# Experts' head: expert 2's loads behind the first two gathers, x turned ahead of the rows' weights, one-hot rows in two parts

## The diff under test

Ahead of expert 2's loads SyncE waits for both buffers of gathered x. The one-hot rows of each choice are made in two instructions (tiles 0 to 4, then 5 to 8), and the sum of the list waits for each part. TensorE turns slot 0's x before the small matmul that spreads the rows' weights. VectorE copies the weights' list after `copy_in(0)`, then unloads x, and takes the spread weights after that; VectorE and ScalarE read the registers of slot 1's place only after `copy_in(0)`.

```diff
+        HALF = 5
...
+                if e == RING - 2:
+                    for b in range(2):
+                        sp.wait_ge(x_loaded[b], 16)
                 if e == RING - 1:
                     sp.wait_ge(S["weights_listed"], 1)
...
-                    if i == 0:
-                        pe.wait_ge(S["hot"], k + 1)
+                    if i in (0, HALF):
+                        pe.wait_ge(S["hot"], 2 * k + (i > 0) + 1)
...
             sum_list(ps[4], tile_w).then_inc(S["weights_summed"], 1)
-            pe.wait_ge(S["weights_out"], 1)
-            nc.tensor.matmul(ps[5][:, 0:SLOTS], listing_w[:], pick[0:3 * LIST, 0:SLOTS], start=True, stop=True).then_inc(S["weights_listed"], 1)
...
             turn(0)
+            pe.wait_ge(S["weights_out"], 1)
+            nc.tensor.matmul(ps[5][:, 0:SLOTS], listing_w[:], pick[0:3 * LIST, 0:SLOTS], start=True, stop=True).then_inc(S["weights_listed"], 1)
             pe.wait_ge(S["in_copied_dve"], 1)
...
-            now, after = place_of(0), place_of(1)
+            now = place_of(0)
             copy_in(0, now)
+            after = place_of(1)
...
-                nc.vector.tensor_tensor(row_hot[:, k], place.unsqueeze(1).broadcast_to([P, NT, P]), wide(at[:, 0, k], P), ALU.is_equal).then_inc(S["hot"], 1)
+                for lo, hi in ((0, HALF), (HALF, NT)):
+                    nc.vector.tensor_tensor(row_hot[:, k, lo:hi], place.unsqueeze(1).broadcast_to([P, hi - lo, P]),
+                                            at[:, 0, k, lo:hi].unsqueeze(2).broadcast_to([P, hi - lo, P]), ALU.is_equal).then_inc(S["hot"], 1)
...
-            first, second = place_of(0), place_of(1)
+            first = place_of(0)
             copy_in(0, first)
-            weights_of_rows()
+            dve.wait_ge(S["weights_summed"], 1)
+            nc.vector.tensor_copy(listing_w[:], ps[4][0:3 * LIST, 0:P]).then_inc(S["weights_out"], 1)
             unload(0)
+            dve.wait_ge(S["weights_listed"], 1)
+            nc.vector.tensor_copy(g.row_w, ps[5][:, 0:SLOTS]).then_inc(S["rows_weighed"], 1)
+            second = place_of(1)
             copy_in(1, second)
             dve.wait_ge(g.gains_loaded, 32)
```

More of the change, by code:

```diff
@@ L3489, in _ @@
             nc.vector.tensor_scalar(g.free_at[:], tiles_i[:, 0], 126, None, ALU.bitwise_and).then_inc(S["free_known"], 1)
[L3491 to L3495, removed]
             dve.wait_ge(S["owners_known"], 1)
```

## The computation

```python
p_group = jax.nn.softmax(g_logits, axis=-1)
g_sel = jnp.argmax(g_logits, axis=-1)
in_group = jnp.take_along_axis(e_logits, g_sel[:, None, None], axis=1)[:, 0]
top_v, top_i = lax.top_k(in_group, TOP_K)                      # TOP_K = 2
w = jnp.take_along_axis(p_group, g_sel[:, None], axis=1) * jax.nn.softmax(top_v, axis=-1)
...
for e in range(N_EXPERTS):
    he = jax.nn.silu(hf @ p['w_exp_gate'][e]) * (hf @ p['w_exp_up'][e])
    out = out + combine[:, e:e + 1] * (he @ p['w_exp_down'][e])
x = x + g2 * out                                               # g2: the gains; then the final RMSNorm
```

## Where the time went without the edit

| | |
|---|---|
| median of 3 runs | 1960.8 us (1958.93 to 1962.81) |
| the profiled execution: its own time, its span | 1962.67 us, 1960.8 us |
| mean granted TensorE clock | 0.955 of full |
| TensorE matmul busy | 1793.2 us, 91% |
| TensorE weight load busy | 1111.0 us, 57% |
| VectorE busy | 836.8 us, 43% |
| ScalarE busy | 425.6 us, 22% |
| GpSimd busy | 157.5 us, 8% |
| DMA | 188.58 MB, mean 96 GB/s |
| 1600 to 1605 us of the span: granted clock, DMA busy, rate | 0.50, full, 364 GB/s |
| 1625 to 1630 us of the span: granted clock, DMA busy, rate | 1.00, a tenth, 39 GB/s |

### Its profile

How to read it: one execution, slowest core, us unless ns; L and a number is a source line. 1 busy time by engine, 2 the same in 40 slices (tenths; PEclk the granted TensorE clock), 3 DMA queues, 4 the chain that set the end, 5 groups by cost and what they waited for, 6 DMA issues and landing times. The chain is left out here.

```text
span 1960.8 us, 26486 instructions
## 1 busy us (share of the span) xinstructions
PE 1793.2 (91%) x10747; PEld 1111.0 (57%) x10747; DVE 836.8 (43%) x1511; ACT 425.6 (22%) x823; POOL 157.5 (8%) x222
## 2 busy tenths in 40 slices
PE   6999989999998999999869999899999959999990
PEld 4575565664445688677447777668844433333330
DVE  3928401302107433455334554443355653444447
ACT  4221021004104111122121222301102212333332
POOL 2000000000000000111011111000000001222210
PEclk8999989999999999999879999999999959999995
DMA  9076551011003110111010000121250187888317
GB/s 319 33 102 193 210 165 43 1 49 43 0 27 56 33 33 11 34 33 24 20 23 2 13 13 13 39 55 33 97 176 33 43 282 241 293 290 298 114 76 283
DMA packets 143682, 188.58 MB, mean 96 GB/s; under 512 B 20913, under 2 KB 117801, under 8 KB 140377
## 3 DMA queue, kind: packets, MB, share of 16 engines
q1 hardware_dynamic: 129210, 155.70, 25.8%
q0 software_dynamic: 8112, 28.04, 4.0%
q10 hardware_dynamic: 6240, 3.15, 0.7%
HBM read 158.32 MB, written 27.37 MB: 95 GB/s over the span
## 5 line engine op out<-in xcount | busy, mean ns | idle before, releaser
L3274 PE MATMUL ex_ps<-ex_ring,ex_xt 128*64 x400 | 179.2, 601 | 4.1 <-DVE ex_xt L3503 4.1
L3276 PE MATMUL ex_ps<-ex_lane_in,ex_xt 128*64 128x512 f32 x400 | 179.2, 601 | 0.0
L3274 PEld LDWEIGHTS ex_ps<-ex_ring,ex_xt 128*64 128x64 f32 x400 | 55.3, 139 | 120.5 <-issue 120.5
L460 PE MATMUL fr_ps<-h,fr_w_gate 128*128 128x364 f32 (+1 forms) x384 | 120.1, 471 | 1.6 <-DMA fr_w_gate<-in_w_gate 1.6
L460 PEld LDWEIGHTS fr_ps<-h,fr_w_gate 128*128 128x128 f32 x384 | 72.0, 190 | 50.6 <-issue 7.3
L1768 PE MATMUL cv_ps<-h,late 128*128 128x364 f32 (+1 forms) x288 | 92.0, 482 | 3.0 <-PEq L3595 3.0
L3295 PE MATMUL ex_ps<-ex_ring,ex_inner_t 128*64 x200 | 91.2, 598 | 2.5 <-ACT ex_lane_down L3347 1.9
L3297 PE MATMUL ex_ps<-ex_lane_down,ex_inner_t 128*64 128x512 f32 x200 | 91.2, 598 | 0.0
L1768 PEld LDWEIGHTS cv_ps<-h,late 128*128 128x128 f32 x288 | 56.2, 196 | 37.9 <-issue 7.2
L3530 DVE COPY ex_inner_t<-ex_ps 128x256 f32<-128x256 f32 x25 | 10.6, 424 | 145.9 <-PE ex_ps L3285 145.9
L2346 PE MATMUL gd_ps<-h,out_w 128*128 128x364 f32 (+1 forms) x192 | 70.0, 498 | 2.5 <-DMA out_w<-in_w_in 2.5
(11 more groups left out here) (659 smaller groups left out, 3302.1 us busy)
## 6 DMA issues: line engine op xcount, KB each, us to landing
fr_y_cols<-in_w_ada SPq DMA_DIRECT2D x8, 2048.0 KB, 7.7
ex_ring<-in_w_exp_gate SPq DMA_DIRECT2D x16, 1024.0 KB, 8.1
ex_ring<-in_w_exp_up SPq DMA_DIRECT2D x16, 1024.0 KB, 11.7
ex_ring<-in_w_exp_down SPq DMA_DIRECT2D x16, 1024.0 KB, 13.1
ex_ring<-ys_dram SPq DMA_DIRECT2D x8, 1024.0 KB, 11.9
mix<-in_x_prompt SPq DMA_DIRECT2D x8, 512.0 KB, 10.4
glu_w_br<-in_w_ada SPq DMA_DIRECT2D x4, 1024.0 KB, 13.6
branch<-in_w_in SPq DMA_DIRECT2D x2, 2048.0 KB, 14.6
```

The lines of the kernel that those rows point to most:

```text
L460: last = nc.tensor.matmul(ps[n][:, 0:width], w_gate[:, j % 2, k], g.h[:, k, at:at + width], start=k == 0, stop=k == KD - 1)
L3274: nc.tensor.matmul(gu_ps[s % 2][A], xt[:, s % 2, k, A], ring_part(place, 2 * FF * k, 2 * FF), start=k == 0, stop=k == KD - 1, skip_group_c ...
L3276: last = nc.tensor.matmul(gu_ps[s % 2][B], xt[:, s % 2, k, B], lane_in[:, s % 2, k], start=k == 0, stop=k == KD - 1, skip_group_check=True)
```

## Forecast, written ahead of the run

TensorE was taken as bound by waits in the 30 us after routing, for the first gather, then slot 1's turned x. A second gate_up 2.1 us later plus 1.6 us of slow steps lost 3.7 us: 1964 us, range 1957.5 to 1968.5.

## Timing with the edit

The edit hardly moved the run time (+0.23%).

| | before | after |
|---|---|---|
| median of 14 runs each | 1960.61 us (1957.68 to 1964.04) | 1965.62 us (1960.05 to 1970.0) |
| ratio after to before | | 1.0023, 95% interval 1.0016 to 1.0031 |
| span of the profiled execution | 1960.8 us | 1963.8 us |
| TensorE matmul busy | 1793.2 us | 1794.2 us |
| mean granted clock | 0.955 | 0.957 |

The kernel became slower by 0.23%, about 4.5 us (0.0023 of 1960.61; the two medians stand 5.0 us apart). The matmuls (10747) and the bytes moved (188.58 MB) are the same; what moved is when things happen in the 50 us behind the routing.

What follows compares the result with a forecast made beforehand.

Steps and rivals of the forecast that it cites:

- the two likeliest outcomes of the forecast: Whole kernel's time: within 0.2% of before, chance 0.43, or slower by over 0.2%, chance 0.44.
- The gather lands in about 4.5 us instead of 8.6: First gather after the routing: with expert 2's loads held back, about 4.5 us from issue to use, not 8.63.
- The one-hot rows in two parts bring it 0.5 us forward: Ahead of the first gather: making the one-hot rows in two parts brings the gather some 0.5 us forward.
- The first slot starts 4.5 us earlier: Slot 0, behind the first gather: its start comes about 4.5 us earlier.
- Expert 2's gate and up land near 1615.5, the gains near 1622: Loads behind the hold: starting near 1606 instead of 1596, gate and up land near 1615.5; gains, issued behind them, near 1622.
- The second gate_up starts 2.1 us later: Slot 1: VectorE's wait for the gains puts the second gate_up near 1624.6, 2.1 us later than before.
- 1.6 us for slow steps after the pause: Second gate_up: after TensorE idles some 7 us, four steps take 0.83 us instead of 0.43, 1.6 us more.
- The sum, 3.7 us: Net loss forecast: second gate_up 2.1 us later plus 1.6 us of slow steps, 3.7 us.
- The 4.5 us won at slot 0 cannot pass the wait for the gains: Between slots 0 and 1: the 4.5 us head start is lost at the wait for the gains.
- The forecast's other side: Strongest way to be wrong: gains in before 1618, 4 us of the head survive, 1957 us; faster by over 0.2%: 0.13.
- Slot 3's wait for expert 4 moves along: Slot 3: its wait for expert 4 shifts along with the 3.7 us loss; no separate size given.

## Afterwards

### Why the prediction was right in its sum, and the step that it missed

The change: expert 2's loads wait for the first two gathers of x (the hold); x is turned ahead of the small matmul for the rows' weights; the one-hot rows are made in two parts. It was forecast to cost 3.7 us; it cost 0.23%, about 4.5 us (1960.61 to 1965.62 us median, interval of the ratio 1.0016 to 1.0031). The interval lies on both sides of the 0.2% that parted the two likeliest outcomes of the forecast (within 0.2%: 0.43, slower by more: 0.44). The profiled executions reach the experts at slightly different times, so times on "the stage's clock" are counted from the issue of expert 0's gate (1578.45 us before, 1579.02 after).

**The main cause** is a wait behind the hold. SyncE issues its loads in order, and the two rows of gains come behind the landing of expert 2's gate and up. Held back, these were issued at 1607.20 us of the changed kernel's span and in at 1617.04; the gains went out then and were in at 1623.46, where before they were issued at 1606.71 and the difference of them was taken at 1613.51. VectorE has the difference of the gains ahead of the weighing of slot 0 and the unload of x for slot 1, so TensorE stood for 7.70 us ahead of the second slot, where it had stood for 0.87. With VectorE's difference put behind that unload, and the order of every DMA as in the changed kernel, the ratio to the kernel before fell from 1.0023 to 1.0000 (0.9991 to 1.0010). With the hold taken out of the change the ratio was 1.0001; with the hold alone in the kernel before it was 1.0018 (1.0007 to 1.0030).

Step by step:

- **The gather lands in about 4.5 us instead of 8.6.** Right: 4.58. The hold alone makes this: with nothing else changed the gathers landed in 4.5, and with all else changed but no hold it took 8.97. The Trainium skill, "DMA: Bandwidth & Descriptors", section "Issuing engines are not separate DMA queues", says that DMAs issued by different engines end on the same 16 DMA engines and interleave. The traces agree: a gather issued by GpSimd took 8.63 us beside SyncE's loads (364 GB/s between 1600 and 1605 us) and 4.58 us without them (0 GB/s from 1600 to 1601 us, when it was issued).
- **The one-hot rows in two parts bring it 0.5 us forward.** Right at TensorE, too large for the gather. TensorE began the sum of the second choice 17.48 us into the stage instead of 17.94, 0.46 us earlier. But the instruction that writes the rows' tokens began at 21.25 instead of 21.47, 0.22 us earlier: VectorE spent 1.43 us on two halves against 1.36 on one, twice, and was still at its other work when the sum was done. Before, it had waited 0.26 us for that sum; after, it did not wait. Even the 0.22 us is small against what the clock does: in the kernel with the hold alone, its one-hot rows in one part, the first gather was issued 21.5 us into the stage, against 21.9 before and 21.7 after. There the mean granted clock was 0.73 from 1599 to 1603 us, where it was 0.50 in the same steps of the other two.
- **The first slot starts 4.5 us earlier.** Right: 4.3 on the stage's clock (29.14 instead of 33.45). With the hold alone it was 3.1 (30.37): there TensorE made the small matmul for the rows' weights first and turned x some 1.5 us after it had landed. The forecast has no term for turning x first.
- **Expert 2's gate and up land near 1615.5, the gains near 1622.** Right in kind and about 1 us early on the stage's clock (38.0 us into the stage instead of 37.1 for gate and up, 44.4 instead of 43.6 for the gains): issued 0.6 us later than forecast, and 9.8 us on the way instead of the 9.2 of expert 0. Expert 2's loads had the third gather beside them and expert 0's had not; that this is the reason is not shown.
- **The second gate_up starts 2.1 us later.** It was 2.9, on the stage's clock (46.94 instead of 44.03).
- **1.6 us for slow steps after the pause.** Right: from the second gate_up's start to the turn behind it 9.09 us instead of 7.46. The Trainium skill, "TensorE: Matmul & The Clock Gate", section "What's actually happening", names two levels only, 1.2 and 2.4 GHz. The trace agrees: granted clock 0.50 in these steps, 1.00 behind them.
- **The sum, 3.7 us.** It was 4.5 at the turn behind the second gate_up (56.03 against 51.49 us on the stage's clock), and 4.5 by the ratio. That gate, up and gains landed some 0.9 us later than forecast makes up the difference. Added to 1960.8 the forecast's sum gives 1964.5; it named 1964.
- **The 4.5 us won at slot 0 cannot pass the wait for the gains.** True and incomplete, and this is the step that was missed: a second wait is hidden under the first. Slot 1's second lane belongs to expert 2, so VectorE and ScalarE copy its weights before they serve slot 1's x; in the changed kernel VectorE waited 9.07 us for them, to 1617.17. With the wait for the gains away, the second gate_up started only 1.1 us earlier than before the change (42.95 against 44.03), and its slow steps took that back (turn behind it at 52.10 against 51.49). The forecast's other side had expert 2's loads land so early that the gains are in before 1618, and 4 us of the head survive. Expert 2's gate and up were in only at 1617.04, so this did not come about; and gains in time alone would not have saved the 4 us.
- **Slot 3's wait for expert 4 moves along.** It did: 2.00 us of pause, 2.40 before. In the profiled execution of after it was not followed by slow steps and in that of before it was (7.45 against 9.16 us from slot 3's gate_up to the turn behind it), which is why the two spans differ by 3.0 us only.

Where the gain went, then: the hold moved expert 2's 3 MB from beside the gather to behind it. The DMA engines were full before (364 GB/s between 1600 and 1605 us) and after the change they moved nothing from 1600 to 1601 us and 178 GB/s from 1601 to 1607, and the first thing that needed the postponed bytes, directly or in SyncE's order, was the very next slot.

### What to carry to other kernels

Holding back a load to let an urgent one through delays everything that is issued behind the held one in the same order, small transfers too: list what the queue has behind it, and who waits for it, before counting the gain. An engine that serves the critical path should not take a late operand ahead of work that doesn't need it; moving three lines of VectorE's program was worth all that the hold had cost. And a start that comes 4 us earlier is worth nothing if the slot behind it waits for data that the same change has made 10 us later.

### What the runs showed of the hardware

The length of TensorE's pause did not tell how long it then worked at the lower clock. Ahead of slot 3's gate_up the pause was 2.40 us in the kernel before and 2.63 us in the one with the hold alone, with opposite outcomes. The timeline of before, at slot 3:

```profile
1648.48 0.64 PE L3274 MATMUL ex_ps<-ex_ring,ex_xt 128*64 x1 [2.40 <-DVE ex_xt L3503]
1648.96 0.71 PE L3274 MATMUL ex_ps<-ex_ring,ex_xt 128*64 x1
1649.46 1.06 PE L3274 MATMUL ex_ps<-ex_ring,ex_xt 128*64 x1
```

and of the kernel with the hold alone:

```profile
1656.58 0.64 PE L3277 MATMUL ex_ps<-ex_ring,ex_xt 128*64 x1 [2.63 <-DVE ex_xt L3506]
1657.05 0.59 PE L3277 MATMUL ex_ps<-ex_ring,ex_xt 128*64 x1
1657.48 0.59 PE L3277 MATMUL ex_ps<-ex_ring,ex_xt 128*64 x1
```

The mean granted clock from 1648.50 to 1651.50 us was 0.63 in the first, and from 1656.60 to 1659.60 us 1.00 in the second. From slot 3's first matmul to the turn behind it that made 9.16 us in the first and 7.45 in the second. Ahead of the second gate_up, pauses of 3.75, 5.24, 5.67 and 7.70 us were followed by 9.15, 10.27, 8.89 and 9.09 us, where the two executions with 0.87 us of idle time took 7.46. The longest was slot 3's gate_up in the kernel with VectorE's difference moved, after a pause of 3.36 us: 10.31 us, with a granted clock of 0.50 from 1651.80 to 1656.80 us. So one profiled execution can stand 1 to 3 us beside another for the clock alone, and of differences of that size the repeated runs decide, while the trace tells where a wait is.
